# Reordering the projection stage of a hybrid decoder layer, with cheaper attention totals, transposes and tail, on eight cores

## What was changed

- The first stage's order comes from tables: `KEYS_AT` says behind how many of the own units each key unit stands, `HIGH_AFTER`, `LOW_AFTER`, `SQUARE_AFTER`, `SUM_AFTER` and `STAT_AFTER` behind which unit a part's steps stand, `KEY_SPLIT_AFTER` where a key slab is split. Keys 2 and 3 are split behind units 28 and 32. The convolution's taps run from unit 14 to 29, the last key unit of the first pair is unit 33.
- The first pair of heads has four key chunks of 256, 256, 256 and 272 columns, so that the first needs parts 0 and 1 of x alone; the second pair keeps three. Key units (0, 0) and (1, 0) share bank 5 (`HELD`) and are evacuated behind unit 19; other key units are evacuated one unit later than they end.
- The first three units (`HALVED`) run in halves: their first 4 matmuls, then their last 4, with the slabs' halves loaded in that order, and 13 filler matmuls in between and behind. Ten warm-ups in place of seven. x_own and norm1 come in one tensor, all loads of the start on the SP queue.
- The low part of x's part 0 and of the first two key slabs goes from GpSimd to VectorE. `release_order` takes the place of a key or value slab for free only two gates later in the order, so that another place is waited on in between.
- The taps accumulate in PSUM (bank 6) and not in `cv`; the last one writes `cv`.
- Attention: the host rotates each old tile so that its first key (index 0) stands last in the sum. Partition 0's row of z and of the sum u, copied by ScalarE (`z_row`, `u_row`), gives the total of all sp so far, and VectorE adds it to one row of the next tile's sp (`add_total`, two instructions on one partition). The matrix `neg_last` or `neg_edge` counts that row for every key. `sum_later`, `after_high`, `after_low` and 4 of the 8 matmuls of `sum_keys` from tile 2 on are gone. For the last tile `weigh` of the tile before goes ahead of `sum_keys`.
- The eight transposes are marked `is_transpose`. `up` is gone: the first three rounds are normed in place in PSUM.
- Tail: the last `down_proj` finishes one half of the columns before the other; the bias of the root is made from the first half's sum; the first half is stored from ScalarE's queue.

The diff, cut to its core:

```diff
-LOAD_BEFORE = (None, 3, 7, 14, 18)
-HIGH_AFTER, SQUARE_AFTER, STAT_AFTER = (0, 3, 7, 12, 16), (0, 4, 8, 13, 17), (3, 7, 11, 17, 21)
+LAST_ROW = 96
+HALVED = 3
+LOAD_BEFORE = (None, 3, 12, 17, 18)
+HIGH_AFTER = (2, 4, 10, 15, 18)
+SQUARE_AFTER = (0, 0, 9, 16, 16)
+STAT_AFTER = (3, 5, 13, 20, 24)
+SUM_AFTER = (0, 0, 11, 19, 20)
+KEYS_AT = (9, 10, 15, 15, 16, 16, 25, 26, 29, 31, 33, 34, 34, 34)
+KEY_SPLIT_AFTER = (5, 8, 28, 32)
+KEY_EVAC_LATER = 1
+LOW_PARTS_DVE = 1
+LOW_AFTER = (4, 5, 10, 17, 21)
+LOW_SLABS_DVE = 2
+HELD_FOR = 2
+GLU_AFTER = 0
+HELD_EVAC_AFTER = 19
-WARM_UPS = 7
+WARM_UPS = 10
+FILL_HALF = (1, 1, 6)
+FILL_REST = (1, 1, 3)
...
+    own = convs + pools + queries + gates
+    units = []
+    for n in range(len(own) + 1):
+        units += [key for key, at in zip(keys, KEYS_AT) if at == n] + own[n:n + 1]
...
+def release_order(s):
+    order = use_order(s)
+    for name in [n for n in order if n[0] in ("key", "value")]:
+        i = order.index(name)
+        units = [k for k in range(i, len(order)) if order[k][0] == "gate"]
+        if len(units) >= HELD_FOR:
+            order.insert(units[HELD_FOR - 1], order.pop(i))
+    return order
...
+    KEY_TILES = {4: [(NT - 2, NT), (NT - 4, NT - 2), (NT - 6, NT - 4), (FIRST, NT - 6)],
+                 3: [(NT - 3, NT), (NT - 6, NT - 3), (FIRST, NT - 6)]}
...
+            e.dma_start(own_block[:, 0:own_half], x_own_d[:, 0:own_half]).then_inc(x_own_in, 16)
+            for i in range(HALVED):
+                first_half = raw_of(STREAM[i])[:, 0:KC // 2, :].rearrange("p k n -> p (k n)")
+                e.dma_start(first_half, stream_d[i][:, 0:SLAB // 2]).then_inc(first_half_in[i], 16)
+            e.dma_start(own_block[:, own_half:], x_own_d[:, own_half:]).then_inc(x_own_rest_in, 16)
...
+                if 1 <= i < NT - 1:
+                    e.activation(as_halves(z_row[i % 2])[last_row(i + 1)], z_bank(i)[0:1], ACT.Copy)\
+                        .then_inc(z_row_done, 1)
...
+            def total_row(i):
+                e.activation(as_halves(u_row)[last_row(i + 1)], z_bank(i)[0:1], ACT.Copy, scale=-1.0)\
+                    .then_inc(u_row_done, 1)
...
+                    running = psum[:, LN_VAR_BANK, c * T:(c + 1) * T]
...
-                        ins = e.scalar_tensor_tensor(out=cv[:, c, :], in0=src, scalar=w, in1=cv[:, c, :],
-                                                     op0=ALU.mult, op1=ALU.add)
+                        ins = e.scalar_tensor_tensor(out=cv[:, c, :] if tap == TAPS - 1 else running, in0=src,
+                                                     scalar=w, in1=running, op0=ALU.mult, op1=ALU.add)
...
+            def add_total(i):
+                row = sp[i % 3][last_row(i), :, :]
+                e.wait_ge(sp_done, i + 1)
+                e.wait_ge(z_row_done, i - 1)
+                e.tensor_tensor(row, row, z_row[(i - 1) % 2][last_row(i), :, :], ALU.add).then_inc(z_row_added, 1)
+                e.wait_ge(z_row_added, i - 1)
+                e.wait_ge(u_row_done, i - 1)
+                e.tensor_tensor(row, row, u_row[last_row(i), :, :], ALU.add).then_inc(total_added, 1)
...
+            for u in range(HALVED):
+                own_unit(u, UNITS[u], slice(0, KC // 2))
+                fill(FILL_HALF[u])
...
-                pairs = [(neg_tri[rows], sp_hi[i % 2][rows]), (neg_tri[rows], sp_lo[i % 2][rows])]
+                counted = neg_tri if i < 2 else neg_edge if i == NT - 1 else neg_last
+                pairs = [(counted[rows], sp_hi[i % 2][rows]), (counted[rows], sp_lo[i % 2][rows])]
                 if i == 1:
                     pairs += [(neg_ones, sp_hi[0]), (neg_ones, sp_lo[0])]
-                if i >= 2:
-                    pairs += [(neg_ones, after_hi[i % 2]), (neg_ones, after_lo[i % 2])]
...
                 e.matmul(psum[:, DOWN_BANK + a, b:b + P], h2[:, m, T - OUT:T], ident[:, :], start=b == 0, stop=False,
-                         skip_group_check=True)
+                         is_transpose=True, skip_group_check=True)
```

More of the change, by code:

```diff
@@ L30, in __init__ @@
         self.FC = ff // P
+        self.HELD = [("key", h, 0) for h in range(2)]
         self.NT, self.EDGE = self.WIN // P + 1, self.WIN % P
         self.PARTS = self.NT // 2
-        self.KEY_CHUNKS = 3
+        self.KEY_CHUNKS = (4, 4, 3, 3)
         self.COL_POOL = 2 * conv
@@ L99, in first_stage @@
         after[gates[(i + 1) * s.KC - 1]].append(("scale_gates", i))
-    last_chunk = s.KEY_CHUNKS - 1
-    for h in range(s.HEADS):
-        after[(queries[0], gates[0])[h] if h < 2 else ("key", h - 2, last_chunk)].append(("split", ("key", h)))
     for i in range(s.KC // 2):
-        after[keys[2 * s.KEY_CHUNKS + i]].append(("split", ("value", i)))
+        after[keys[second_pair + i]].append(("split", ("value", i)))
     for i, kind in enumerate(("mean", "var", "silu")):
-        after[keys[2 * s.KEY_CHUNKS + i]].append((kind,))
+        after[keys[second_pair + i]].append((kind,))
     after[gates[-1]].append(("sigmoid",))
@@ L551, in _ @@
                     e.dma_start(final_g[:, :], final_norm_d.partition_broadcast(P)).then_inc(final_g_in, 16)
[L552 to L555 removed]
+            e.wait_ge(y_done[1], 1)
+            e.dma_start(y_d[:, DM // 2:DM], y[:, DM // 2:DM]).then_inc(stored, 16)
             e.wait_ge(stored, 32)
@@ L986, in _ @@
                     e.wait_ge(x_own_rest_in, 16)
-                e.tensor_scalar(xg[:, k, :], x_own[:, k, :], col("norm1", k), None, ALU.mult).then_inc(xg_done, 1)
+                e.tensor_scalar(xg[:, k, :], x_own[:, k, :], norm1_sb[:, k:k + 1], None, ALU.mult).then_inc(xg_done, 1)
             for step in STEPS:
                 kind = step[0]
-                if kind == "unit" and step[1][0] == "key":
+                if kind == "evac":
                     key_evac(step[1])
+                if kind == "low" and step[1] < LOW_PARTS_DVE:
+                    x_low(e, step[1])
                 if kind == "split":
                     kv_scale(step[1])
-                if kind == "square":
+                    if KV.index(step[1]) < LOW_SLABS_DVE:
+                        kv_low(e, KV.index(step[1]))
+                if kind == "sum":
                     part_sum(step[1])
@@ L1405, in down_proj @@
                 e.wait_ge(g_hi_done, j + 1)
+                if j == FC - 1:
+                    e.wait_ge(g_lo_done, j + 1)
+                    for a, ns in enumerate(halves):
+                        last = passes(psum[:, DOWN_BANK + a, :], (high, low), (w_high[:, ns], w_low[:, ns]), False, True)
+                        last.then_inc((down_half, down_mm)[a], 1)
+                    return
                 for a, ns in enumerate(halves):
@@ L1412, in down_proj @@
                 for a, ns in enumerate(halves):
-                    last = e.matmul(psum[:, DOWN_BANK + a, :], low, w_high[:, ns], start=False, stop=j == FC - 1,
+                    last = e.matmul(psum[:, DOWN_BANK + a, :], low, w_high[:, ns], start=False, stop=False,
                                     skip_group_check=True)
-                    if j == FC - 1 and a == 0:
-                        last.then_inc(down_half, 1)
                 last.then_inc(down_mm, 1)
@@ L1451 @@
               ffn_dw_w.shape[1])
+    late = s.EDGE + (s.NT - 3) * P
+    order = [np.roll(np.arange(s.EDGE), 1)]
+    for at in range(s.EDGE, late, P):
+        order += [np.arange(at, at + LAST_ROW), np.roll(np.arange(at + LAST_ROW, at + P), 1)]
+    order = np.concatenate(order + [np.arange(late, s.OWN)])
     slabs = []
```

300 lines of the change are left out of this document (152 added, 148 removed).

## What the kernel has to compute

```python
hn = rms_norm(h, norm1)
u_conv, u_pool, q, k, v, gates = split(hn @ w_in)      # 512 | 256 | 512 | 512 | 512 | 3*1024
a, gate = split(u_conv)
c = causal_dwconv(a * sigmoid(gate), dw_w, dw_b)       # 31 taps, 256 channels
y_a = silu(layer_norm(c)) @ w_conv_out + b_conv_out
y_b = pool_mixer(u_pool)                               # trailing means over 2/4/8/16, minus the token
# stick-breaking attention, 4 heads of 128, strictly causal:
z = q k^T / sqrt(128);  log_keep = -softplus(z)
a = exp(z + log_keep + sum of log_keep over the later keys)
y_c = (a v) @ w_attn_out
h = h + (sum_i sigmoid(gates_i) * y_i) @ w_o
u = causal_dwconv(rms_norm(h, norm2) @ w_up)           # 3 taps, 2*3072 channels
h = h + (gelu(u_gate) * u_val) @ w_down
return rms_norm(h, final_norm)
```

## Baseline

| | us |
|---|---|
| median of 3 runs | 375.31 |
| lowest and highest | 375.3 and 406.54 |
| the profiled execution's own time | 364.8 |
| its span (slowest core, core 3) | 363.1 |
| spans of the cores | 357.4 to 363.1 |

### Profiler output for the unedited kernel

One profiled execution on the slowest core, in us unless ns is written; L12 is line 12 of the kernel. 1 busy time (PEld: TensorE's weight loads), 2 busy tenths in 40 slices (PEclk: granted clock), 3 DMA queues, 4 the chain that ended last, 5 costly groups with the idle time before them and its releaser, 6 DMA issues.

```text
span 363.1 us, 6079 instructions; the slowest of 8 cores (357.4 to 363.1 us)
## 1 busy us (share of the span) xinstructions
PE 343.8 (95%) x2454; PEld 323.4 (89%) x2454; DVE 180.9 (50%) x361; ACT 146.6 (40%) x272; POOL 108.8 (30%) x73
## 2 busy tenths in 40 slices
PE   4999999799799999999999999999999999999993
PEld 4989999798699998888888699999999999999992
DVE  1243559999844322544344464128665653333332
ACT  1345554001301572544444301364556554445534
POOL 2317345004322220200000021216455655544420
PEclk9799999999969999999999999999999999999997
DMA  7999999540392463433320099999999999991001
GB/s 187 331 316 338 330 312 302 124 118 0 85 240 83 173 236 121 166 116 117 116 59 2 21 255 311 327 347 352 328 322 323 336 301 329 300 332 54 2 0 58
DMA packets 20619, 74.13 MB, mean 204 GB/s; under 512 B 2416, under 2 KB 2672, under 8 KB 20208
## 3 DMA queue, kind: packets, MB, share of 16 engines
q1 hardware_dynamic: 20304, 73.43, 63.6%
q10 hardware_dynamic: 288, 0.33, 0.6%
HBM read 73.22 MB, written 0.52 MB: 203 GB/s over the span
## 4 chain that ended last, share of the span: by engine, by line
PE 68%; DVE 12%; DMA 8%; ACT 3%; POOL 3%; issue 3%; SPq 2%; DVEq 0%; ACTq 0%
PE psum L1396 24%; PE psum L1155 5%; PE psum L1157 5%; PE psum L1156 5%; DMA early_raw<-weights 5%; DVE cv L919 5%; PE psum L1370 4%; PE psum L1185 3%; PE psum L1407 3%; PE psum L1409 3%; PE psum L1413 3%; DMA raw<-weights 3%; PE psum L1297 2%; PE psum L1311 2%; PE psum L1228 2%
## 5 line engine op out<-in xcount | busy, mean ns | idle before, releaser
L1396 PEld LDWEIGHTS psum<-hn_normed,raw 128*128 128x128 f32 x672 | 78.3, 190 | 1.8
L1396 PE MATMUL psum<-hn_normed,raw 128*128 128x130 f32 x672 | 78.5, 274 | 0.0
L641 POOL TENSOR_TENSOR slab_lo<-raw,slab_hi 128x1024 fp32r<-128x1024 f32 x24 | 56.9, 2373 | 53.5 <-ACT slab_hi L798 53.5
L1185 PE MATMUL psum<-xg,raw 128*128 128x130 f32 (+2 forms) x384 | 52.7, 301 | 8.1 <-DMA raw<-weights 8.1
L1185 PEld LDWEIGHTS psum<-xg,raw 128*128 128x128 f32 x384 | 51.5, 210 | 8.8 <-issue 8.8
L1118 DVE SCALAR_TENSOR_TENSOR acc<-psum,cols,acc 128x128 f32<-128x128 f32 x42 | 14.7, 351 | 40.1 <-ACT acc L828 40.1
L798 ACT ACTIVATE slab_hi<-raw 128x1024 fp32r<-128x1024 f32 x24 | 24.9, 1042 | 0.0
L828 ACT ACTIVATE acc<-psum,cols 128x128 f32<-128x128 f32 x42 | 16.8, 448 | 18.7 <-PE psum L1396 18.7
L1155 PE MATMUL psum<-x_hi,wk_hi 128*128 128x384 f32 x64 | 22.4, 350 | 0.8 <-POOL wk_lo L587 0.8
L629 POOL TENSOR_TENSOR gate<-gate 128x130 f32<-128x130 f32 x8 | 3.7, 460 | 64.8 <-DVE gate L1083 64.8
L1156 PE MATMUL psum<-x_lo,wk_hi 128*128 128x384 f32 x64 | 21.4, 335 | 0.0
(11 more groups left out here) (182 smaller groups left out, 645.3 us busy)
## 6 DMA issues: line engine op xcount, KB each, us to landing
raw<-weights SPq DMA_DIRECT2D x117, 512.0 KB, 7.6
early_raw<-weights SPq DMA_DIRECT2D x12, 512.0 KB, 14.7
x_past<-x_past SPq DMA_DIRECT2D x2, 1024.0 KB, 15.5
x_past<-x_past SPq DMA_DIRECT2D x1, 1088.0 KB, 17.3
raw<-weights SPq DMA_DIRECT2D x2, 256.0 KB, 7.4
final_g<-final_norm SPq DMA_DIRECT2D x1, 512.0 KB, 6.3
y<-y_sb SPq DMA_DIRECT2D x2, 256.0 KB, 2.2
x_past<-x_past SPq DMA_DIRECT2D x1, 384.0 KB, 10.5
```

What stands on the lines that cost most here:

```text
L641: e.tensor_tensor(slab_lo[j % SPLITS][:, :], raw_of(("down", j))[:, :, :].rearrange("p k n -> p (k n)"), slab_hi[j % SPLITS][:, :].bitcast ...
L1185: last = e.matmul(psum[:, unit_bank(u), 0:TC - t0], w[:, k, :], xg[:, k, t0:TC], start=k == 0, stop=k == KC - 1)
L1396: last = e.matmul(psum[:, UP_BANKS[j % 3] + which, 0:T], w[:, k, :], normed[:, k, :], start=k == 0, stop=k == KC - 1)
```

## Forecast, written ahead of the run

TensorE was taken as the bound, with idle time and half clock in the first stage from late slabs. Savings of 9.9 + 3.1 + 0.8 + 1.1 = 14.9 us from 375.3 gave 360.4 us, range 354 to 369.

## Timing with the edit

Run time went down by 4.9%.

| | before | after |
|---|---|---|
| median of the executions, us | 375.3 | 347.45 |
| the profiled execution's own time, us | 364.8 | 346.87 |
| its span, us | 363.1 | 344.8 |
| spans of the cores, us | 357.4 to 363.1 | 342.9 to 344.8 |

The ratio of the times is 0.951, with a 95% interval of 0.947 to 0.956: 5% faster. Some executions of this program run one die or both at a lower clock; these are left out of the ratio and of all that follows, the 375.3 us from which I started is one of them, and where the profiled execution of an experiment had such a die, only its other cores are read. That settles the 10.5 us which the prediction could not explain: before takes 364.4 to 366.1 us on its own, after 346.9 to 348.6. The step is 18 us; I forecast 14.9. As a ratio I forecast 360.4 / 375.3 = 0.960, and 0.951 was measured.

A forecast was written before the change was run, and what follows sets the result against it.

The forecast's parts named there:

- the 10.5 us: Whole kernel before: the median of the runs lay 10.5 us above the profiled execution, unexplained from one trace.
- The taps in PSUM: ... I take no change.: First stage, VectorE: a tap written to PSUM costs what it did in SBUF, 374 ns; size 0.
- My bound of -6 us: First stage: lower bound on VectorE's time for 62 tap instructions, at 278 ns each.
- rival 1: First stage: VectorE becomes the bound between units 12 and 26, 6.6 us more, 367.0 us; chance 0.17.
- Key 2 is split behind a key unit ... its place is next in SP's order.: First stage, SP queue: a late key split causes its 20.7 us wait, and all slabs behind it stand.
- I take 2.5 us of waits that stay.: First stage: TensorE's remaining waits after the change, 2.5 us (0 to 8.3), where idle time was 8.3.
- Fillers +3.0: First stage: the 13 filler matmuls, queued ahead of real work, cost TensorE 3.0 us.
- start -1.0: First stage: first matmul at 7.4 us in place of 8.43, bounds 6.4 and 8.4; 1.0 us saved.
- Key units of 256 columns +0.3: First stage: three key units of 2.91 us and one of 3.10 per head add 0.3 us in all.
- Attention, transposes, MLP, tail.: Later stages: fewer sum_keys matmuls -3.1 us, marked transposes -0.8, MLP 0, shorter chain and split stores at the end -1.1.

The follow-up runs named there:

- a_taps: The changed kernel with the running sum of the taps back in SBUF, all else as changed: 350.81 us against 346.87.
- b_rel8: Kernel before with places of key and value slabs counted as free eight gates later: no time given, spans 356.7 to 360.6 us (cores 0 to 5).
- b_taps: Kernel before with the taps accumulating in PSUM, nothing else changed: 357.13 us against 364.8.
- a_whole: Changed kernel with only the first unit in halves, seven warm-ups and no fillers: 347.23 us against 346.87.
- a_keyslate: Changed kernel with key units (0, 0) and (1, 0) three own units later: 358.41 us against 346.87.

## Review

### Why the prediction was right, and where not

The direction, the later stages and the place (the first stage, idle time and half clock) were right. The forecast of 360.4 us and its range, from 354 us on, were too high. The base was 10 us too high; from 365.2 us my sum gives 350.3, and 347.5 was measured. The rest is in the first stage. With the taps left in SBUF (a_taps) the step is 365.2 - 350.8 = 14.4 us, close to the 14.9 forecast: what my sum lacks is the taps. That the rest fits so well is in part luck: the fillers cost 3.0 us less than I took, and the start gave 1.0 less.

- **"The taps in PSUM: ... I take no change."** This is the step that failed, a term sized at 0. Undone in after it costs 3.9 us; alone in before it gives 8.3. I took the mean of 374 ns for the price of a tap, when the median was 345 ns, a tap followed the last by 266 ns, and single taps of up to 5 us stood beside GpSimd. The mean of core 3 couldn't even show the longest: there it was a first tap, of L915, which is another group than the one I read (L919). My bound of -6 us was made of 62 small savings and not of this. I had the row that shows it (1454 against 351 ns) and the rule of the Trainium skill ("GPSIMD Engine Reference", section 1, Specifications) on the shared interfaces, and gave neither a time for the taps; rival 1 priced six such hits, at 1.1 us, on other instructions. I saw a price per tap, where some 4.5 us in one place were decisive, since VectorE was late for everything behind it.
- **Rival 1, VectorE as the bound between units 12 and 26**: it is what before suffered from, and what a_taps shows in small. In after, with the taps out of GpSimd's way, TensorE doesn't wait.
- **"Key 2 is split behind a key unit ... its place is next in SP's order."** The slab was key 3's. The long SP wait was real, but it isn't what kept the stage long: without it the cores of before gain about 1 us on average (b_rel8), two gates more or less do nothing in either kernel, and with the SP wait still at 16.7 us b_taps gains 6.3. I had read one core, and its 3.43 us with the half clock don't come back in each execution.
- **"I take 2.5 us of waits that stay."** None stayed behind the third unit. With the taps in SBUF 1.8 to 3.4 us a core do (a_taps), for a norm sum and mostly an evacuation, so the term was sound for the price of a tap that I took, and fell with it.
- **Fillers +3.0, start -1.0.** Both 0 to within the spans: they stand in time that TensorE would spend waiting for slabs. The first matmul came at 5.1 to 5.6 us, ahead of my bound of 6.4, and the cut stayed where it was. The stage ends at 123.3 us where I had 126.7: 3.0 for the fillers and 2.5 for waits too many, 1.0 for the start too few, which makes 122.2; the other 1.1 us I can't place.
- **Key units of 256 columns +0.3.** One took 2.94 us by its own (2.91 forecast). What I missed is their use: I counted them as time, and only noted that they use no slab. They fill the shortage at 28 us.
- **Attention, transposes, MLP, tail.** -3.1, -0.8, 0 and -1.1 forecast, -3.4, -0.7, -0.2 and -0.7 measured. No wait at the last tile (0.3 forecast): the chain's rows at 189.17 and 190.07 follow without a gap. In the tail, I counted 0.58 us for the second square, but in before it started only 0.4 us behind the last matmul's end (357.2 and 357.60), and in after 0.03 (339.57 and 339.60).

What stays open: how the 4.9 us between b_taps and after divide between the early key units and the other tables. The two were not tried apart in before. Nor is it known what sets which cores of before wait longest for a slab; it changes between executions. And in after one multiply of two SBUF tensors (L963) still takes 2.51 us beside GpSimd, where its equal takes 0.48; no run moves it. No run combines edits in a way that beats after; a_whole, the simpler form of its start, equals it.

### What to carry to other kernels

A mean over a group of equal instructions hides a few that stood; look at the longest one and at what GpSimd did beside it, before taking the mean for the price. Read a wait on all cores before making it the cause: on one core it can come and go between executions. And two edits that remove the same waits have gains that don't add. Where GpSimd works through long SBUF instructions, give VectorE's short ones an input or output in PSUM, above all if many things wait behind them. While weights are short, put the work there that needs none.

### What the runs showed of the hardware

- A VectorE instruction of 128x130 elements with all its tensors in SBUF took up to 2518 ns beside a GpSimd subtraction of about 2.4 us, and 4984 to 5050 ns beside one of 4.9 us, against 345 ns in the median. With the running sum in PSUM the longest of 58 was 395 ns (b_taps, all cores). GpSimd stands as well: in before one split of a key slab took 4.22 us beside taps, in b_taps 2.38.
- A tap with one SBUF and one PSUM input, written to PSUM, took 341 to 365 ns on average, about as much as the median one from SBUF (345 to 352, over the cores of before).
- An instruction on one partition of 520 elements took 0.70 to 0.74 us on VectorE and 0.60 on ScalarE, as on 128 partitions.
- A float32 transpose marked as such took 0.109 us of TensorE, unmarked 0.223; the matmuls behind the eight took 0.2 us longer.
- Behind some waits TensorE's granted clock fell: to 0.50 for over four us behind one of 3.43 us (before, core 3), to 0.50 behind one of 4.5 (b_taps, core 6, 28 to 30 us), to a mean of 0.70 over four us behind one of 2.6 (a_keyslate, core 1). Behind a wait of 3.41 us on core 0 of before it stayed at 1.00.
